# Expert stage of a hybrid decoder layer: tokens as the stationary operand, all three matrices in split passes, loops unrolled, 16 KB runs

**Profiler page.** One profiled execution on the slowest core, in us unless ns is written; L12 is line 12 of the kernel. 1 busy time (PEld: TensorE's weight loads), 2 busy tenths in 40 slices (PEclk: granted clock), 3 DMA queues, 4 the chain that ended last, 5 costly groups with the idle time before them and its releaser, 6 DMA issues.

```text
span 946.0 us, 12004 instructions
## 1 busy us (share of the span) xinstructions
PE 829.1 (88%) x4942; PEld 695.9 (74%) x4942; DVE 477.5 (50%) x796; ACT 268.7 (28%) x337; POOL 108.2 (11%) x156
## 2 busy tenths in 40 slices
PE   3994699919999999989999965999999999999950
PEld 2443689719867888878777855999899999899940
DVE  4699719996133148364335455334334434333417
ACT  4241552150243223144343120222223222223201
POOL 4054204500000000000010005100000000000020
PEclk9997859959999999999999965999999999999985
DMA  9522002943522223440230482999999999999225
GB/s 290 155 89 89 12 1 90 117 152 128 173 89 89 89 98 119 184 166 13 89 90 1 160 302 105 302 363 353 344 341 351 355 341 349 333 349 341 89 85 199
DMA packets 78724, 174.70 MB, mean 185 GB/s; under 512 B 8160, under 2 KB 12832, under 8 KB 78624
## 3 DMA queue, kind: packets, MB, share of 16 engines
q1 hardware_dynamic: 65840, 150.74, 47.4%
q0 software_dynamic: 5200, 16.36, 5.5%
q10 hardware_dynamic: 7648, 7.10, 2.4%
HBM read 163.19 MB, written 14.92 MB: 188 GB/s over the span
## 4 chain that ended last, share of the span: by engine, by line
PE 79%; DVE 12%; issue 3%; DMA 3%; POOL 2%; ACT 1%; SPq 0%; POOLq 0%; DVEq 0%; ACTq 0%
PE bank L1467 76%; PE bank L1470 3%; DVE greg L897 2%; DVE hreg L897 2%; DMA slot<-in_w_in_dram 2%; DVE kvreg L897 2%; POOL slot_r L484 1%; DVE areg L897 1%; DMA greg<-y_d,slot_i 1%; DVE newton L901 1%; DVE areg L1051 1%; ACT kvreg L680 0%; DMA y_d<-greg 0%; DVE lam L897 0%; DVE areg_r L897 0%
## 5 line engine op out<-in xcount | busy, mean ns | idle before, releaser
L1467 PEld LDWEIGHTS bank<-greg,slot 128*128 128x128 f32 x2048 | 234.3, 194 | 3.5 <-issue 1.7
L1467 PE MATMUL bank<-greg,slot 128*128 128x96 f32 x2048 | 234.2, 277 | 1.4 <-DVE greg L1364 1.4
L1467 PE MATMUL bank<-slot_r 128*128 128x512 f32 (+1 forms) x576 | 173.4, 368 | 2.3 <-POOL slot_r L484 2.3
L1467 PEld LDWEIGHTS bank<-slot_r 128*128 128x128 f32 x576 | 104.0, 189 | 21.0 <-POOL slot_r L484 2.9
L897 DVE TENSOR_TENSOR slot_r<-slot,ureg_r 128x2048 fp32r<-128x2048 f32 x32 | 71.9, 2288 | 80.5 <-ACT ureg_r L843 80.5
L1467 PE MATMUL bank<-slot_r,greg_r 128*128 128x512 f32 (+1 forms) x256 | 90.2, 393 | 0.0
L1467 PE MATMUL bank<-ureg_r,greg_r 128*96 128x512 f32 x256 | 83.8, 399 | 0.0
L897 DVE TENSOR_TENSOR greg<-greg,bank 128x512 f32<-128x512 f32 (+2 forms) x48 | 22.2, 464 | 116.2 <-PE bank L1467 116.2
L897 DVE TENSOR_TENSOR slot_r<-slot,slot_r 128x2048 fp32r<-128x2048 f32 x24 | 53.9, 2286 | 34.1 <-ACT slot_r L649 34.0
L649 ACT ACTIVATE slot_r<-slot 128x2048 fp32r<-128x2048 f32 x32 | 59.3, 1903 | 35.6 <-PE bank L1467 18.1
L852 ACT ACTIVATE greg<-bank 96x512 f32<-96x512 f32 x16 | 9.5, 592 | 205.5 <-PE bank L1467 205.5
(11 more groups left out here) (245 smaller groups left out, 1033.7 us busy)
## 6 DMA issues: line engine op xcount, KB each, us to landing
slot<-in_exp_w_dram SPq DMA_DIRECT2D x48, 2048.0 KB, 10.8
slot<-in_w_in_dram SPq DMA_DIRECT2D x6, 2048.0 KB, 13.8
slot<-in_x_wkv_dram SPq DMA_DIRECT2D x4, 2048.0 KB, 7.9
y_d<-greg ACTq DMA_DIRECT2D x16, 384.0 KB, 6.6
slot<-in_w_out_dram SPq DMA_DIRECT2D x2, 2048.0 KB, 8.1
slot<-in_x_wq_dram SPq DMA_DIRECT2D x2, 2048.0 KB, 10.1
slot<-in_x_wo_dram SPq DMA_DIRECT2D x2, 2048.0 KB, 7.6
hreg<-in_x_dram SPq DMA_DIRECT2D x4, 512.0 KB, 5.1
```

Of the source, the lines that this page charges most:

```text
L1467: return nc.tensor.matmul(o_, lhsT=l_, rhs=r_, start=first, stop=last)
```

**Timings so far.**

- median of the runs: 950.3 us
- span of the profiled execution, first to last instruction: 946.0 us
- busy share of PE, DVE, ACT, POOL: 88%, 50%, 28%, 11%
- first and last of the experts' ups start: 580.20 and 905.1 us
- mean granted TensorE clock: 0.931
- moved by DMA: 174.70 MB, mean 185 GB/s

**Computes.**

```python
def hierarchical_moe(zn, ...):
    # comb (tokens x 16): the weight of each expert for each token, two nonzero per token
    out = jnp.zeros_like(z)
    for e in range(N_EXPERTS):
        hid = jax.nn.silu(z @ w1[e]) * (z @ w3[e])      # 1024 -> 512
        out = out + comb[:, e:e + 1] * (hid @ w2[e])    # 512 -> 1024
    return out.reshape(b, s, d)

h = h + hierarchical_moe(rms_norm(h, norm_ffn[l]), ...)
return rms_norm(h, norm_final)
```

**Patch.** The expert stage is rewritten.

- **Ups.** The gathered rows, transposed, are rounded by ACT (`round_rows`) and split by DVE (`split_rows`) instead of copied. They are now the stationary operand (128x96), and w1 and w3 move, 512 columns a pass, in three split passes per k-tile. The result lies with tokens on partitions. So silu and the product run on 96 partitions x 512, and PE transposes hid in four pieces into bank 6; ACT rounds it, DVE splits it.
- **Weights.** Each matrix is rounded and split in two halves (`round_half` on ACT, `split_half` on DVE); the high parts rotate through four half buffers, so half n waits until PE has used half n-4. The low part overwrites the slot.
- **Order.** The matrices come as w1, w3 of an expert and then w2 of the expert before. PE: ups of e, row transposes of e+1, downs of e-1, transposes of hid of e. Halves 0 and 1 are prepared ahead of the wo2 residuals, 2 and 3 during routing. DVE splits the rows of expert 0 ahead of the slot arithmetic; POOL scatters the slot list behind gather 5.
- **Runs.** A partition now reads eight (w2: four) neighbouring rows of a matrix, 16 KB in one piece. The k-tiles so hold other rows than before; DVE writes the normalised rows and hid with a stride (`k_inner`, `f_inner`) so that the operands fit.
- **Draining.** ACT drains both banks of y.
- All loops over experts are unrolled; POOL no longer copies an index and waits for each gather.

```diff
...
+        slots_of = lambda r, at_, k: r[:, at_:at_ + k * CAP].rearrange("p (k t) -> p k t", k=k)
+        zs_hi, zs_lo = ([slots_of(greg_r, at_ + KD * CAP * a, KD) for a in range(2)] for at_ in (2048, 3584))
+        silu, hid = greg[0:CAP, 5120:5632], greg[0:CAP, 5632:6144]
+        ysb = [greg[0:CAP, 6144 + D * a:6144 + D * (a + 1)] for a in range(2)]
+        ht_hi, ht_lo = slots_of(areg_r, 0, 4), slots_of(areg_r, 4 * CAP, 4)
+        half_hi = [kvreg_r[:, 0:2048], kvreg_r[:, 2048:4096], ureg_r[:, 0:2048], ureg_r[:, 2048:4096]]
...
-        w13 = (exp_w1[0].rearrange("e (k p) f -> e p k f", p=P), exp_w3[0].rearrange("e (k p) f -> e p k f", p=P))
-        w2v = exp_w2[0].rearrange("e (k p) n -> e p k n", p=P)
+        EXPERT_CHUNKS = [(0, 0), (1, 0)] + [(c, e) for x in range(1, NE) for c, e in ((0, x), (1, x), (2, x - 1))] + [(2, NE - 1)]
+        SLOT_ORDER = [2, 0, 3, 1, 4, 5]
+        CHUNK_AT = {ce: j for j, ce in enumerate(EXPERT_CHUNKS)}
+        N_HALVES = 2 * len(EXPERT_CHUNKS)
...
+        def product_done(c, e):
+
+            return half_used, 2 * CHUNK_AT[c, e] + 2
+
+        def half_parts(n):
+
+            k = 2 if EXPERT_CHUNKS[n // 2][0] == 2 else 4
+            at_ = slice(2048 * (n % 2), 2048 * (n % 2 + 1))
+            return tuple(r.rearrange("p (k n) -> p k n", k=k) for r in (half_hi[n % 4], ring_r[chunk_slot(n // 2)][:, at_]))
+
+        w13 = (exp_w1[0].rearrange("e (p k) f -> e p k f", p=P), exp_w3[0].rearrange("e (p k) f -> e p k f", p=P))
+        w2v = exp_w2[0].rearrange("e (p k) n -> e p k n", p=P)
...
-            with sp.Fori(1, NE // 2) as i:
-                for a in range(2):
-
-                    load_expert(2 * i + a, a, 0, up_done, 2 * i + a - 1)
-                    load_expert(2 * i + a, a, 1, gate_done, 4 * i + 2 * a - 2)
-                    load_expert(2 * i + a, a, 2, down_done, 4 * i + 2 * a - 2)
+            def load_chunk(j):
+                c, e = EXPERT_CHUNKS[j]
+                s_ = chunk_slot(j)
+                src = w13[c][e] if c < 2 else w2v[e]
+                sp.dma_start(expert_chunk(s_, 8 if c < 2 else 4), src).then_inc(slot_loaded[s_], 16)
+
...
+            for j in range(RING, len(EXPERT_CHUNKS)):
+
+                sp.wait_ge(half_used, 2 * (j - RING) + 2)
+                load_chunk(j)
...
+            def gather(e):
+                if e >= 2:
+                    pool.wait_ge(xg_used, e - 1)
+                pool.indirect_dma_start(out=xg[e % 2], out_offset=None, in_=z_d,
+                                        in_offset=bass.IndirectOffsetOnAxis(ap=idx_first[:, e:e + 1], axis=0)).then_inc(gathered[e % 2], 16)
...
+            for e in range(NE):
+                gather(e)
+                if e == 5:
+                    list_slots()
...
-            with pool.Fori(1, NE // 2) as i:
-                for a in range(2):
-
-                    pool.wait_ge(xg_used, 2 * i + a - 1)
-                    gather(2 * i + a, a)
-                    pool.wait_ge(gathered[a], 16 * i + 16)
...
+            def round_half(n):
+                act.wait_ge(*chunk_loaded(n // 2))
+                if n >= 4:
+
+                    act.wait_ge(half_used, n - 3)
+                half = slice(2048 * (n % 2), 2048 * (n % 2 + 1))
+                act.activation(half_hi[n % 4], ring[chunk_slot(n // 2)][:, half], ACT.Copy).then_inc(half_rounded, 1)
+
+            act.wait_ge(psum_filled, filled("pv", 7))
+            round_half(0)
+            round_half(1)
...
+            act.wait_ge(psum_filled, filled("route", NT - 1))
+            round_half(2)
             act.wait_ge(e_shift, 1)
             act.activation(r4[1], r4[2], ACT.Exp).then_inc(e_exp, 1)
+            round_half(3)
...
+            def round_rows(e):
+                act.wait_ge(xg_used, e + 1)
+                    act.activation(zs_hi[e % 2][:, 4 * c:4 * c + 4, :], bank[c][:, 0:4 * CAP].rearrange("p (k t) -> p k t", k=4),
+                                   ACT.Copy).then_inc(zs_rounded, 1)
+
+            def y_out(e):
+                act.wait_ge(*product_done(2, e))
+                if e >= 2:
+
+                    act.wait_ge(y_stored[e % 2], 16 * (e // 2))
+                for n in range(2):
+                    act.activation(ysb[e % 2][:, HALF * n:HALF * (n + 1)], bank[4 + n][0:CAP, :], ACT.Copy).then_inc(y_drained, 1)
+
+            def y_store(e):
+                act.wait_ge(y_drained, 2 * e + 2)
+                act.dma_start(y_d[e * CAP:(e + 1) * CAP, :], ysb[e % 2]).then_inc(y_stored[e % 2], 16)
+
+            round_rows(0)
+            for e in range(NE):
+
+                if e > 0:
+                    n4 = 2 * CHUNK_AT[0, e] + 4
+                    round_half(n4)
+                act.wait_ge(*product_done(0, e))
+                act.activation(silu, bank[2][0:CAP, :], ACT.Silu).then_inc(silu_ready, 1)
+                if e > 0:
+                    round_half(n4 + 1)
+                n0 = 2 * CHUNK_AT[0, e + 1] if e + 1 < NE else None
+                if n0 is not None:
+                    round_half(n0)
+                    round_half(n0 + 1)
+                    round_rows(e + 1)
+                    round_half(n0 + 2)
+                else:
+                    for n in range(2):
+                        round_half(N_HALVES - 2 + n)
+                if e > 0:
+                    y_out(e - 1)
+                if n0 is not None:
+                    round_half(n0 + 3)
+                act.wait_ge(ht_filled, e + 1)
+                act.activation(ht_hi, bank[6][:, 0:4 * CAP].rearrange("p (k t) -> p k t", k=4), ACT.Copy).then_inc(ht_rounded, 1)
+                if e > 0:
+                    y_store(e - 1)
+            y_out(NE - 1)
+            y_store(NE - 1)
...
+            def split_half(n):
+                dve.wait_ge(half_rounded, n + 1)
+                half = slice(2048 * (n % 2), 2048 * (n % 2 + 1))
+                s_ = chunk_slot(n // 2)
+                lo_of(ring_r[s_][:, half], ring[s_][:, half], half_hi[n % 4]).then_inc(half_split, 1)
+
+            split_half(0)
+            split_half(1)
...
-                V.scalar_tensor_tensor(out=xn[:, t, :], in0=h[:, t, :], scalar=rs_z[:, t:t + 1], in1=gain_ffn,
-                                       op0=ALU.mult, op1=ALU.mult).then_inc(z_normed, 1)
+                k_inner = lambda a: a.rearrange("p (q k) -> p q k", k=KD)
+                V.scalar_tensor_tensor(out=xn[:, t, :].rearrange("p (k q) -> p q k", k=KD), in0=k_inner(h[:, t, :]), scalar=rs_z[:, t:t + 1],
+                                       in1=k_inner(gain_ffn), op0=ALU.mult, op1=ALU.mult).then_inc(z_normed, 1)
...
+            split_half(2)
+            split_half(3)
+
+            def split_rows(e):
+                for c in range(2):
+                    dve.wait_ge(zs_rounded, 2 * e + c + 1)
+                    lo_of(zs_lo[e % 2][:, 4 * c:4 * c + 4, :], bank[c][:, 0:4 * CAP].rearrange("p (k t) -> p k t", k=4),
+                          zs_hi[e % 2][:, 4 * c:4 * c + 4, :]).then_inc(zs_split, 1)
+
+            dve.wait_ge(z_stored, 16 * NT)
+            split_rows(0)
...
+            for e in range(NE):
+                if e > 0:
+                    n4 = 2 * CHUNK_AT[0, e] + 4
+                    split_half(n4)
+                    split_half(n4 + 1)
+                n0 = 2 * CHUNK_AT[0, e + 1] if e + 1 < NE else None
+                if n0 is not None:
+                    split_half(n0)
+                dve.wait_ge(silu_ready, e + 1)
+                dve.wait_ge(*product_done(1, e))
+                f_inner = lambda a: a.rearrange("t (q k) -> t q k", k=4)
+                tt(hid.rearrange("t (k q) -> t q k", k=4), f_inner(silu), f_inner(bank[3][0:CAP, :]), ALU.mult).then_inc(hid_ready, 1)
+                if n0 is not None:
+                    split_half(n0 + 1)
+                    split_rows(e + 1)
+                    split_half(n0 + 2)
+                    split_half(n0 + 3)
+                else:
+                    for n in range(2):
+                        split_half(N_HALVES - 2 + n)
+                dve.wait_ge(ht_rounded, e + 1)
+                lo_of(ht_lo, bank[6][:, 0:4 * CAP].rearrange("p (k t) -> p k t", k=4), ht_hi).then_inc(ht_split, 1)
...
+            pe.wait_ge(act_drained, counts["act"])
+
+            def transposes(e):
+                pe.wait_ge(gathered[e % 2], 16 * (e // 2) + 16)
+                if e > 0:
+
+                    pe.wait_ge(zs_split, 2 * e)
...
+            def up(e, c, b_):
+                for x in range(2):
+                    n = 2 * CHUNK_AT[c, e] + x
+                    pe.wait_ge(half_split, n + 1)
+                    w = half_parts(n)
+                    for k in range(4):
+                        ins = three(b_[0:CAP, :], (zs_hi[e % 2], zs_lo[e % 2]), w, (slice(None), 4 * x + k), (slice(None), k),
+                                    x + k == 0, x == 1 and k == 3)
+                    ins.then_inc(half_used, 1)
+
+            def down(e):
+                pe.wait_ge(ht_split, e + 1)
```

(64 more changed lines are left out.)

167 lines of the change are left out of this document (31 added, 136 removed).

**Estimate beforehand.** PE was taken to set the 20.49 us expert period, transfers running level. At 18.0 a period the experts end at 877.0 against 910.97; span 912.0, plus 4.3 outside it, gives 916 us, range 906 to 936.

**Effect.** Change in run time: -3.9%.

The changed kernel takes 914.95 us in the median of four runs (911.89 to 916.37), the kernel before 950.88 on the same chip: ratio 0.9608, 95% interval 0.9571 to 0.9644. The profiled execution of after took 916.36 us, its span is 914.5. Forecast were 916.0 and a span of 912.0, so the total fits more closely than its terms.

The account below looks back on a forecast made before the run.

Parts of the forecast that it names:

- PE's period: PE's work per expert: ups 11.24, downs 5.62, row transposes 0.61, hid transposes 0.31; sum 17.78 us against 20.49.
- Transfers: Expert loads: 7.08 MB a period in 18.0 us, between 17.3 and 18.7; rival that they keep 347 GB/s, chance 0.09.
- the period is the larger of the two: Expert stage: the period is the larger of PE's 17.78 and the transfers' 18.0 us.
- Splits: DVE 16.3 and ACT 14.4 us a period; rival that they bind, 930 us, chance 0.23 shared with in-between transfers.
- The margin counts only half: DVE's row splits end 0.7 us before PE wants them; an overrun is shared over two periods, as the chain spans two.
- the upper price of 2.5 for the product: DVE's strided hid product, taken as 1.2 us; at 2.5 the margin is overdrawn by 0.6, 0.3 a period.
- Start: Before the first ups: early splits covered by idle time, first transposes near 577.0, first ups at 580.5 against 580.20.
- while gather 0 is under way: At the start, DVE splits halves 2 and 3 (4.5 us) during gather 0, issued at 572.09.
- First and second ups: First ups end at 595.1 including a 3.35 us slow start; second ups at 599.6, PE idle some 3 us between.
- End: Last expert: ups at 851.6, last downs 24.8 us into the walk, ACT's drain done at 877.0 against 910.97; tail unchanged.
- Slot list at no cost: On POOL, the slot list's nine transfers move behind gather 5, with gather 6 queued behind them; counted as 0 us.
- the slot wait does not bind: Weight slots: w1's next matrix is rounded 20.6 us after its slot comes free, and lands 10.8 us after issue.

Follow-up runs that it names:

- fewer bytes: New kernel with half of w2's load left out for every expert but the first; 914.98 us, against 913.41 for the new kernel unchanged.
- the longer chain's run: New kernel with DVE's hid product done twice in every expert; 921.41 us, ratio 0.9653 to the kernel before.
- the two kernels with shortened compute: New kernel with two of three expert passes left out and splits cut to 128 columns; 893.19 us with 16 KB runs, 899.03 with old runs.
- both ends mended: New kernel with gather 0 ahead of two splits, first-expert row split ahead of a half, last y drain shared with DVE; 905.77 us, ratio 0.9516.

**Why the prediction was right or wrong.**

*PE's period*: right. The sum of 17.78 stands at 17.70; a pass is 0.23, as the downs' row said, and with fewer bytes every period is 17.69 or 17.70. This term is the gain: 2.79 us a period.

*Transfers*: near in its value by luck, wrong in its reason. 18.0 was taken and 18.18 measured where nothing else binds. But the loss in the old 2 KB stretches was read as a property of the runs; short runs reach 384 GB/s too. The 347 of the earlier trace rows was what PE asked for, and the share of 0.98 beside it was no sign that the engines could move no more. The step "the period is the larger of the two" left out the lead of six matrices. Fourteen periods took 249.97, a mean of 17.86, against 252.0 forecast.

The Trainium skill's rule in "DMA: Bandwidth & Descriptors", section "Where 436 GB/s comes from", that about 358 GB/s per core binds, is not borne out: 394 and 396 GB/s stood for 120 us here.

*Splits*: DVE 15.8 a period (16.3 said), ACT 14.0 (14.4), product 1.09 (1.2), the row split ends at 17.0 (17.1), margin 0.7. "The margin counts only half" was wrong; by the longer chain's run, the upper price of 2.5 for the product would have made each period 0.7 longer (an estimate: 2.5 - 1.09 - 0.68), not 0.3.

*Start*: the step that failed. The first ups came at 585.96, not 580.5. 2.85 of it is the front, which took longer in the profiled run (indices at 573.87 against 571.02); the same kernel again had them at 571.32, so this part is spread and not the change. The rest, 2.6, is "while gather 0 is under way": the two splits were counted as lying beside the gather, and they held its issue for 3.4 us.

The Trainium skill states in "SBUF — State Buffer", section "Who interferes with whom", that a VectorE instruction with two SBUF inputs contends with a GpSimd instruction that reads SBUF; the runs agree, 4.35 us against 0.96.

*First and second ups*: mis-sized. The slow start was put at 3.35 and cost 1.4 (12.61 for 11.2); from first to second ups 17.02 us for 19.1. PE idled there 3.0 us in two waits (0.54 and 2.49), as forecast, but the idle time made the passes behind it slow again, another 1.4, in no term.

*End*: the last downs began 19.05 us behind the last ups (19.1 said), after 1.81 us idle (2 said). They then took 7.4 instead of 5.7, slow again; in the same kernel's other trace they took 5.8 behind the same idle time, so that this is a matter of the run.

*Slot list at no cost*: right, and its old place would have cost about 10 us. *Landing times*: "the slot wait does not bind" held until about expert 11 and then failed. It set the 20.6 us that a slot leaves against a landing of 10.8, read where PE and not the transfers set the pace. The landings rose to 17.7 in the median and 21.7 at the most. Three matrices landed too late and cost ACT 4.1 us of waiting; the two late periods stand at the first and the third of them.

*The sum*: first ups 5.5 late; -2.1 to the second; -2.0 over the periods; +1.6 up to ACT's last drain (879.9 for 877.0); a tail 0.5 shorter than assumed. That is the span's 2.5 over 912.0. The 4.3 us added for what lies outside the span mixed it with the spread of the runs; it is 1.9 here (916.36 - 914.5). The two errors cancel. The period's gain was reasoned and came; that the total fits to about 1 us is luck.

**What to carry to other kernels.**

A busy share of the DMA engines near 1 does not say that they are full (0.96 stood beside 343 GB/s, 1.01 beside 394); what the transfers can do showed when the compute was made short. A landing time that is read while the transfers have room is not the one they have when they are the limit: 10.8 us became 21.7. When work is moved under a transfer, look also at the engine that *issues* it: two subtractions in the wrong place cost more than three microseconds. And once the steady state is at its bound, read the first and the last period: three small edits there gave another 7.6 us.

**What the runs showed of the hardware that was not expected.**

Small transfers land later beside long runs, where the transfers are near their limit. In the new kernel with 16 KB runs the gathers land in 12.1 us and the stores of y in 10.2; with 2 KB, in 8.0 and 5.9; in the two kernels with shortened compute 11.2 and 8.4 against 7.3 and 5.8. In the old kernel, at 344 to 347 GB/s, only the stores do: 8.7 against 6.6, while the gathers land in 8.1 us with either. Two of the rows, of the new kernel with the old runs:

```profile
y_d<-greg ACTq DMA_DIRECT2D x16, 384.0 KB, 5.9
...
greg<-z_d,idx_first POOLq DMA_INDIRECT x16, 8.0
```

By the Trainium skill, "DMA: Bandwidth & Descriptors", section "Queues, rings and completion order", each DMA engine takes turns between queues a whole packet at a time. The later landings of the new kernel agree with it; that the gathers of the old kernel are not later is left open.

PE's granted clock fell to its lower level, 1.2 GHz, behind the idle time of 2.5 us ahead of the second ups in each of the seven traces that have it, and not behind 0.55 or 1.17 us in the trace with both ends mended. Behind the 1.81 us ahead of the last downs it fell in two of seven traces, after's among them (0.57 from 872 to 876); in the same kernel's other trace it stayed at 1.00, 2.4 GHz, from 870 to 874. The row of that trace, and two windows of after, around the second ups:

```profile
869.94 0.47 PE L1503 MATMUL bank<-ureg_r,areg_r 128*96 128x512 f32 x1 [1.81 <-DVE areg_r L943]
```

```profile
598.00:602.00 4.00, 1.95 (x16) 1.35 (x14) 3.16 (x3) 2.57 (x4) 2.33 (x1) 1.00 1.00 356
602.00:606.00 4.00, 3.02 (x7) 2.06 (x8) 4.00 (x5) 2.28 (x3) 0.78 (x1) 0.60 0.97 406
```
